# Four accumulation banks in the output stages, and another order of work in the last recurrent pair

### What is the reference?

```python
def rglru_block(h, w_in, conv_w, conv_b, w_a, b_a, w_i, b_i, lam, w_out):
    xb, yb = jnp.split(h @ w_in, 2, axis=-1)
    gate = jax.nn.gelu(yb, approximate=True)
    xb = causal_dwconv(xb, conv_w, conv_b)
    xh = xb.reshape(B, T, LRU_BLOCKS, LRU_BLOCK_DIM)
    r = jax.nn.sigmoid(jnp.einsum('bthi,hij->bthj', xh, w_a) + b_a).reshape(B, T, LRU_WIDTH)
    i = jax.nn.sigmoid(jnp.einsum('bthi,hij->bthj', xh, w_i) + b_i).reshape(B, T, LRU_WIDTH)
    log_a = -LRU_C * r * jax.nn.softplus(-lam)
    a = jnp.exp(log_a)
    u = jnp.sqrt(-jnp.expm1(2.0 * log_a)) * (i * xb)
    _, hs = lax.associative_scan(combine, (a, u), axis=1)
    return (hs * gate) @ w_out                       # lru_out
...
    return out.reshape(B, T, N_Q_HEADS * HEAD_DIM) @ w_o          # wo, added to x
...
    h = h + jnp.einsum('bse,ed->bsd', y, w_out_even[i])           # even_out
...
    h = h + jnp.einsum('bse,ed->bsd', y, w_out_odd[i])            # odd_out
```

### What was edited?

Banks by name, and the order of the last pair.

A table gives each of the four output stages four banks: `wo`, `even_out` and `odd_out` take the two unit banks and the two score banks, `lru_out` the four banks that it had for its first units. A unit there waits for the bank's use four units before (`u - LEAD` products done) in place of two units before (`u - 1`). In the last recurrent pair, VectorE rounds the first gate ahead of the sums and does the second convolution ahead of the scan step of the pair before; ScalarE rounds that gate between the exponentials and the tanhs, and does the last pair's tanhs ahead of its second GELU.

```diff
+        score_bank = [*unit_bank, ps_s0, ps_s1]
+        out_bank = {"wo": score_bank, "lru_out": wide_bank, "even_out": score_bank, "odd_out": score_bank}
...
+            def out_unit(name, i, j):
+
+                u = i * RING + (BASE[name] + j)
+                unit(u, j, act, own=(out_bank[name][j], u - LEAD))
...
             for j in range(2, RING):
-                unit(BASE["wo"] + j, j, act)
+                out_unit("wo", 0, j)
             with pe.Fori(1, UNITS["wo"] // RING) as i:
                 for j in range(RING):
-                    unit(i * RING + (BASE["wo"] + j), j, act)
+                    out_unit("wo", i, j)
...
             unit(b + 3, 3, act, own=(wide_bank[3], y_taken(last, 1)))
-            unit(b + 4, 0, act, own=(unit_bank[0], b + 1))
-            unit(b + 5, 1, act, own=(unit_bank[1], b + 2))
-            unit(b + 6, 2, act)
-            unit(b + 7, 3, act)
-            with pe.Fori(2, UNITS["lru_out"] // RING) as i:
+            with pe.Fori(1, UNITS["lru_out"] // RING) as i:
                 for j in range(RING):
-                    unit(i * RING + (BASE["lru_out"] + j), j, act)
+                    out_unit("lru_out", i, j)
...
-                        lo_half(u, j, wide_bank[j] if name == "lru_out" and known(i) and i == 0 else None)
+                        lo_half(u, j, out_bank[name][j] if name in out_bank else None)
...
-            def lru_decay(i):
+            def lru_decay(i, between=None):
...
                     a.activation(prt[:, s * SEQ:(s + 1) * SEQ], pr[:, s, 0:SEQ], ACT.Exp, scale=spl[:, 0, m:m + 1],
                                  bias=spl[:, 0, m:m + 1]).then_inc(lru_exp, 1)
+                if between:
+                    between()
...
-            lru_decay(i - 1)
-            gate_split(i, 0)
+            lru_decay(i - 1, lambda: gate_split(i, 0))
             lru_conv(i, 0)
             lru_roots(i - 1)
             gate_split(i, 1)
             lru_conv(i, 1)
             out_split(0)
             lru_gelu(i, 0)
-            lru_gelu(i, 1)
             out_split(1)
             lru_tanhs(i)
+            lru_gelu(i, 1)
             lru_decay(i)
...
-                        product(u, j, wide_bank[j] if name == "lru_out" and known(i) and i == 0 else None)
+                        product(u, j, out_bank[name][j] if name in out_bank else None)
...
             lru_inputs(i - 1)
+            gate_tail(i, 0)
             lru_sums(i - 1)
-            gate_tail(i, 0)
             lru_taken(i, 0, 1)
             lru_conv(i, 0)
             lru_taken(i, 1, 0)
             gate_tail(i, 1)
+            lru_conv(i, 1)
             lru_scan(i - 1, 0)
-            lru_conv(i, 1)
             out_tail(0)
```

More of the change, by code:

```diff
@@ L801, in _ @@
             for j in range(2, RING):
-                unit(b + j, j, act)
+                out_unit("even_out", 0, j)
             with pe.Fori(1, UNITS["even_out"] // RING) as i:
                 for j in range(RING):
-                    unit(i * RING + (BASE["even_out"] + j), j, act)
+                    out_unit("even_out", i, j)
             v_tokens = [store[:, S_VT, kt * P:(kt + 1) * P] for kt in range(QT)]
@@ L856, in _ @@
             for j in range(2, RING):
-                unit(b + j, j, act)
+                out_unit("odd_out", 0, j)
             with pe.Fori(1, UNITS["odd_out"] // RING - 1) as i:
                 for j in range(RING):
-                    unit(i * RING + (b + j), j, act)
+                    out_unit("odd_out", i, j)
             for j in range(RING - 1):
-                unit(b + KT - RING + j, j, act)
+                out_unit("odd_out", KT // RING - 1, j)
             def last_unit(u, slot):
@@ L1335, in body @@
                     for j in range(RING):
-                        lo_half(i * RING + (b + j), j)
+                        lo_half(i * RING + (b + j), j, out_bank["odd_out"][j])
                         split(i * RING + (b + j + 1 + LEAD), j + 1 + LEAD)
@@ L1345, in closing @@
                 for j in range(RING - 1):
-                    lo_half(b + KT - RING + j, j)
+                    lo_half(b + KT - RING + j, j, out_bank["odd_out"][j])
                     finished(KT // RING - 1, j)
@@ L2002, in body @@
                             tail(u + LEAD, j + LEAD)
-                        product(u, j)
+                        product(u, j, out_bank["odd_out"][j])
                         v.tensor_tensor(x[:, m, :], x[:, m, :], prod[:, :], ALU.add).then_inc(x_done, 1)
@@ L2013, in closing @@
                         tail(b + m + LEAD, j + LEAD)
-                    product(b + m, j)
+                    product(b + m, j, out_bank["odd_out"][j])
                     v.tensor_tensor(x[:, m, :], x[:, m, :], prod[:, :], ALU.add).then_inc(x_done, 1)
```

### What did one profiled run look like?

The page is one execution under the profiler, slowest core; times in us unless marked ns, Lnnn a source line. Parts: engine busy times, 40 slices in busy tenths (PEclk is TensorE's granted clock), DMA queues, the critical chain, the costliest instruction groups (busy, mean ns, idle before and its releaser), DMA issues.

```text
span 3149.8 us, 52304 instructions
## 1 busy us (share of the span) xinstructions
PE 3114.4 (99%) x18922; PEld 2770.5 (88%) x18922; DVE 2315.4 (74%) x3613; ACT 1651.8 (52%) x2211; POOL 8.0 (0%) x12
## 2 busy tenths in 40 slices
PE   8999999999999999999999999999999999999998
PEld 7988888888888899988888888888898888888887
DVE  7877886787677878888866876887676677666665
ACT  5664554454455467745544544554546554444444
POOL 1000000000000000000000000000000000000000
PEclk9999999999999999999999999999999999999999
DMA  6335555555555545565555555555434445444443
GB/s 223 124 130 180 192 191 199 178 186 200 174 190 190 200 161 176 178 214 182 191 200 175 186 188 188 191 180 210 170 123 167 161 174 173 173 166 169 171 173 134
DMA packets 81489, 561.57 MB, mean 178 GB/s; under 512 B 9553, under 2 KB 10577, under 8 KB 14289
## 3 DMA queue, kind: packets, MB, share of 16 engines
q1 hardware_dynamic: 81360, 559.87, 50.8%
HBM read 557.73 MB, written 2.10 MB: 178 GB/s over the span
## 4 chain that ended last, share of the span: by engine, by line
PE 88%; DMA 4%; DVE 4%; ACT 3%; issue 1%; SPq 0%; DVEq 0%; ACTq 0%
PE unit L314 49%; PE unit L317 25%; DMA raw<-in_even_b 2%; DVE w_tail L1364 2%; ACT w_head L904 2%; PE unit L532 1%; PE unit L534 1%; PE unit L533 1%; PE unit L584 1%; PE unit L582 1%; PE unit L583 1%; DMA raw<-in_lru_y 1%; PE o L403 1%; DMA raw<-in_lru_out 1%; PE unit L706 0%
## 5 line engine op out<-in xcount | busy, mean ns | idle before, releaser
L1364 DVE TENSOR_TENSOR w_tail<-raw,w_head 128x2048 fp32r<-128x2048 f32 (+1 forms) x540 | 1208.8, 2240 | 148.9 <-ACT w_head L904 145.6
L904 ACT ACTIVATE w_head<-raw 128x2048 fp32r<-128x2048 f32 (+1 forms) x540 | 1013.2, 1876 | 510.1 <-DMA raw<-in_up 136.6
L314 PE MATMUL unit<-h,w_head 128*128 128x512 f32 x4912 | 1198.0, 392 | 0.0
L314 PEld LDWEIGHTS unit<-h,w_head 128*128 128x128 f32 x4912 | 902.3, 188 | 175.3
L317 PE MATMUL unit<-h,w_tail 128*128 128x256 f32 x4912 | 665.9, 284 | 0.0
L317 PEld LDWEIGHTS unit<-h,w_tail 128*128 128x128 f32 x4912 | 632.6, 191 | 20.7 <-issue 2.7
L314 PE MATMUL unit<-act,w_head 128*128 128x512 f32 x2384 | 580.2, 391 | 4.8 <-DVE prod L1373 4.8
L314 PEld LDWEIGHTS unit<-act,w_head 128*128 128x128 f32 x2384 | 438.4, 188 | 92.0 <-issue 5.9
L911 ACT ACTIVATE lo<-unit 128x256 f32<-128x256 f32 x465 | 178.0, 383 | 605.6 <-PE unit L317 588.0
L1373 DVE TENSOR_TENSOR prod<-unit,lo 128x256 f32<-128x256 f32 x465 | 196.7, 423 | 395.6 <-ACT lo L911 394.0
L317 PE MATMUL unit<-act,w_tail 128*128 128x256 f32 x2384 | 323.8, 283 | 0.0
(11 more groups left out here) (296 smaller groups left out, 2583.8 us busy)
## 6 DMA issues: line engine op xcount, KB each, us to landing
raw<-in_up SPq DMA_DIRECT2D x192, 1024.0 KB, 4.8
raw<-in_down SPq DMA_DIRECT2D x96, 1024.0 KB, 4.8
raw<-in_odd SPq DMA_DIRECT2D x64, 1024.0 KB, 4.8
raw<-in_even_b SPq DMA_DIRECT2D x32, 1024.0 KB, 4.8
raw<-in_attn SPq DMA_DIRECT2D x24, 1024.0 KB, 4.9
raw<-in_wo SPq DMA_DIRECT2D x16, 1024.0 KB, 4.8
raw<-in_lru_x SPq DMA_DIRECT2D x16, 1024.0 KB, 4.8
raw<-in_lru_y SPq DMA_DIRECT2D x16, 1024.0 KB, 4.9
```

The costliest lines, as they stand in the source:

```text
L314: pe.matmul(bank[:, :], w_head[:, slot, k * P:(k + 1) * P], src[:, k, :], start=k == 0, stop=False)
L904: a.activation(w_head[:, slot, 0:width], raw[:, r, 0:width], ACT.Copy).then_inc(head_done, 1)
L1364: v.tensor_tensor(w_tail[:, slot, 0:width], raw[:, slot % 2, 0:width], w_head[:, slot, 0:width].bitcast(F32), ALU.subtract).then_inc(tail_ ...
```

### How fast was the old version?

| | |
|---|---|
| median of 3 runs | 3155.39 us (3152.31 to 3156.89) |
| the profiled execution's own time | 3151.62 us |
| its span in the trace | 3149.8 us |
| TensorE matmul busy | 3114.4 us, 99% of the span |
| VectorE busy | 2315.4 us, 74% |
| ScalarE busy | 1651.8 us, 52% |
| mean granted TensorE clock | 0.998 |
| HBM | 178 GB/s mean |

### Did it help?

Run time stayed within half a per cent, down by 0.24%.

The changed kernel takes 3145.39 us (median of 12 runs, 3141.75 to 3148.74) against 3153.01 us before (12 runs): 7.6 us less, ratio 0.9976 with a 95% interval of 0.9968 to 0.9984. The profiled execution took 3146.76 us; its span is 3145.0 us, where the one of before had 3149.8 us.

What follows compares the result with a forecast made beforehand. TensorE was taken to bound the kernel almost everywhere; 4.8 + 1.9 + 1.2 gave 7.9 us, with perhaps a microsecond from the clock offset by waits that only move. Forecast 3147.4 us, range 3142.5 to 3153.0.

Steps and rivals of the forecast that it cites:

- the term for the banks: Starts of the output stages: four TensorE waits for a product, 4.8 us in all, longest 2.2 us, counted as gained.
- the 3.1 us for the new order of the last pair: Last recurrent pair: the gates' wait of 1.9 us and the `w_tail` wait of 1.2 us, both counted as gain.
- TensorE's wait of 1.9 us ahead of the gates: Last pair: the gates' matmuls wait 1.9 us; the convolution put first ends some 2.3 us sooner and removes it.
- the one of 1.2 us on the output weights: Wait on `w_tail`: should shrink with the last tanhs sooner, though the next loads may cap it; 1.2 us counted.
- The cause that the prediction gave for the gates' wait: Last pair: the second convolution runs behind a scan step begun at 1302.64, its last split beginning at 1306.83; not issue.
- the lower clock: Last pair's 16 us window: granted clock 0.89 on average, a loss of about 1.8 us, part of which may return.
- The load of the first output unit: Last pair: the gate rounded sooner lets the first load of the output weights start sooner.
- the 1.31 us that VectorE stood idle for this load: Last pair: VectorE's split at 1308.57 had stood idle 1.31 us for the first load of the output weights.
- The way to slower: Scan, later tanhs and sums delay output weights; no wait goes, four 1.8 us clock dips: 3162.6 us; slower chance 0.04.

### Why was the prediction right in sum and wrong in its parts?

**What made the kernel faster.** The four banks did, all of it that the runs resolve: alone, with the last pair's order as before, they take 7.85 us off (3144.98 against 3152.83 us), and the new order alone 0.6 us, in an interval that holds zero (ratio 1.0001, 0.9992 to 1.0010). The prediction gave 3147.4 us for a measured 3145.39 us. It started from 3155.39 us, the median of three runs, where twelve runs give 3153.01 us, and its terms add up to 7.9 us for a measured 7.6 us. That the sums agree so closely is luck: the term for the banks was too small, and the 3.1 us for the new order of the last pair brought nothing that the runs can tell from zero.

**The banks: the mechanism was right, the size was too small.** The prediction said that a unit of an output stage waits for a bank that VectorE has not yet emptied, and counted 4.8 us, the four waits that the trace lists on a product. The four banks alone are worth 7.85 us by the medians (5.0 to 11.0 us by the interval), and 6.5 us by the lengths of the four output stages in seven traces, four with two banks and three with four. Two things are missing from the listed waits.

- A wait is counted from the modelled end of the last matmul. A 256-column matmul is recorded with 0.28 us, but in an unbroken row the next one starts 0.12 us after it, so each stop costs, as an estimate from these two figures, some 0.16 us more than its row says, 0.6 us for four.
- In two of four traces with two banks the granted clock fell within the unit that had waited in `lru_out`: its 16 head matmuls ran 5.3 us at a mean clock of 0.68, part of the time at the lower level of 1.2 GHz (in one of the two, 1.00 up to 1351 us and 0.50 from 1352 to 1354 us), where the same matmuls take 3.65 us in an undisturbed unit. That is 1.7 us, which no row of waits shows, and which the trace of before did not have. The Trainium skill, "TensorE: Matmul & The Clock Gate", section "What's actually happening", says that the gate knows two states, half and full rate, and nothing in between; the 0.68 agrees, as a mean over a stretch that holds both.

The mean listed wait of the four traces with two banks, 4.9 us, plus 0.6 us, plus 1.7 us in half of them is 6.4 us; the lengths of the stages gave 6.5 us.

**Where the waits are.** The prediction put all four at the starts of the stages. That holds for `wo`, `even_out` and `odd_out`. In `lru_out` it is the seventh unit that waits: the fifth unit's product comes late because VectorE, in its program's order, first does the rest of the eighth unit's weights, which had to be loaded; ScalarE copies the fifth unit's second half at 1346.35 us, behind the rounding of the same weights. Kernel before, VectorE (start, duration, operation); TensorE begins the seventh unit at 1349.29 us:

```profile
1346.18 2.29 DVE L1364 TENSOR_TENSOR w_tail<-raw,w_head 128x2048 fp32r<-128x2048 f32 x1 [0.47 <-ACT w_head L904]
...
1348.72 0.42 DVE L1373 TENSOR_TENSOR prod<-unit,lo 128x256 f32<-128x256 f32 x1
```

That these places matter is borne out by two runs. With four banks in `lru_out` alone the kernel took 4.7 us less (2.2 to 7.9 us); the part of `lru_out` behind its interleaved units fell from 79.7 to 77.4 us, and the other three stages kept the length that they have on two banks (897.2, 487.4 and 86.8 us, against 897.2, 487.2 and 87.0 us). With four banks in no more than the first ring of each stage (two rings in `lru_out`), the lengths of the four stages add up to 0.6 us more than with the four banks throughout and the old order; the time of that kernel, 5.6 us less with an interval of 3.2 to 8.8 us, would not settle it by itself. The Trainium skill, "Perfetto Trace Analysis", section "Matmul Optimizations", advises to put all eight PSUM banks to use; in these traces the extra ones paid at four places in the span.

**The last pair: the step that failed.** The prediction counted TensorE's wait of 1.9 us ahead of the gates and the one of 1.2 us on the output weights as gain, 3.1 us in all. The new order alone returned 0.6 us by the medians, and at most 2.5 us by its interval. The cause that the prediction gave for the gates' wait was right: with the convolution moved ahead of the scan step the wait vanished (0.2 us in the changed kernel), and the lower clock with it (0.89 to 1.00 in such a window). But no time came of either: with the convolution moved alone, 1.9, 1.2 and 2.2 us of waits on gates, weights and bank became none, 2.9 (0.9 and 2.0) and 2.8 us, so 5.7 us in place of 5.3 us, and the kernel took 3153.41 us against 3152.83 us. What sets the end of the pair in the traces is the work that VectorE and ScalarE hand to each other for the four first output units: weights' rest, scan steps, tanhs, sums. From the start of the first unit's rest to the end of the fourth's it takes 21.1 to 21.3 us in all eight traces, four of which are:

| order | from, us | to, us | length, us |
|---|---|---|---|
| before | 1308.57 | 1329.86 | 21.29 |
| convolution ahead, alone | 1307.28 | 1328.57 | 21.29 |
| gate and tanhs, alone | 1309.41 | 1330.52 | 21.11 |
| the whole new order, with the banks | 1309.85 | 1330.97 | 21.12 |

The swap of convolution and scan step gives 0.00 us there, the earlier tanhs 0.18 us: the first tile's tanhs go ahead, but in the changed kernel the second tile's wait 1.40 us for VectorE's scan step of the pair before, which no part of the change moves out of the way.

The load of the first output unit did start sooner, as forecast: 3.65 us behind the start of VectorE's rest of the last whole recurrent unit in place of 5.25 us. But the 1.31 us that VectorE stood idle for this load were not the price of the old order; the load landed late in that one execution. ScalarE began to round it 7.3 us after its issue, and 4.8 to 6.5 us after it in the seven other traces. In the three other traces with the old order VectorE does not stand idle for it, and TensorE's waits ahead of the gates and on these weights are 2.1 to 2.5 us together, where the trace of before has 3.1 us; in two of the three there is none on the weights. ScalarE's rounding of that load, kernel before, then the banks alone, and VectorE's rest of it with the banks alone:

```profile
1306.61 1.92 ACT L904 ACTIVATE w_head<-raw 128x2048 fp32r<-128x2048 f32 x1 [3.85 <-DMA raw<-in_lru_out]
```

```profile
1304.32 1.91 ACT L907 ACTIVATE w_head<-raw 128x2048 fp32r<-128x2048 f32 x1 [1.27 <-DMA raw<-in_lru_out]
```

```profile
1307.45 2.28 DVE L1367 TENSOR_TENSOR w_tail<-raw,w_head 128x2048 fp32r<-128x2048 f32 x1
```

From the rest of the last whole recurrent unit to that of the first output unit VectorE takes 14.55 us in the trace of before, 13.14 to 13.16 us in the three other traces with the old order, and 13.06 and 13.09 us in the two with the whole new order: the sooner load is worth about 0.1 us.

**The way to slower** (no wait goes, and dips of the clock come on top) did not happen: the time fell by 7.6 us, and the dip at the gates went with the wait. A part of its mechanism showed, as the waits on the first output units' weights grew from 1.2 to 3.3 us.

**What stays open.** The 7.85 us of the banks by the medians and the 6.5 us by the traces differ by less than the interval, and so do the 7.85 us and the 5.6 us of four banks in the first rings only. How often the clock falls behind the bank wait is known from four executions only, two with and two without, and why it fell in just these two is not shown.

### What carries over to other kernels?

Before a wait of the bounding engine is counted as gain, follow the engine that feeds it: if that engine's own row of work keeps its length under the new order, the wait can move to the next thing it delivers, as it did here. And an idle gap that one trace shows can be one late load: look for it in a second execution. A wait on a buffer that is merely taken, as the bank was, is another matter, since a free buffer shortens nobody's work and delays nobody's. Where a wait is on the path, its price can be more than its row (4.9 us listed, 6.5 us by the stages here): look at the spacing of starts, and at the granted clock of the stretch behind it.

### What did the runs show of the hardware?

The granted clock fell behind waits of TensorE of only 2.0 and 2.8 us for a bank (mean 0.68 over the next 5.3 us) and did not fall in the same place behind 2.2 us in two other executions. In the last pair, the four kernels with a gates' wait of 1.9 to 2.5 us all show a clock of 0.89 over 16 us, and the four with a wait of 1.0 us or less show 1.00.

One execution can differ from the next by one load that lands late, where a stage has no slack for it. The late first load of `lru_out` in the trace of before, 7.3 us from issue to rounding, is one. In the profiled execution of after, a weight load in the recurrent stage, issued at 1208.11 us, was rounded from 1215.63 us, 7.5 us later; the same load before took 4.9 us (1207.33 to 1212.24). ScalarE's rows, kernel after and kernel before:

```profile
1215.63 1.91 ACT L907 ACTIVATE w_head<-raw 128x2048 fp32r<-128x2048 f32 x1 [3.50 <-DMA raw<-in_lru_y]
```

```profile
1212.24 1.92 ACT L904 ACTIVATE w_head<-raw 128x2048 fp32r<-128x2048 f32 x1 [0.90 <-DMA raw<-in_lru_y]
```

The instructions there are the same in both kernels. Against the trace of before, TensorE falls back by 1.2 us right behind this load, at 1236 to 1242 us, and by 0.35 and 0.5 us more at 1262 and 1288 us, the cause of which no row here shows: its last start in the recurrent units moves from 1304.9 to 1307.0 us, where the stage began 0.1 us apart, at 1100.4 and 1100.5 us. The profiled execution of before was 1.4 us faster than its kernel's median and the one of after 1.4 us slower, so the two spans, 4.8 us apart, understate the 7.6 us of the medians.
